# Making 20 of 24 adaLN chunks inside retention instead of in a stage ahead of the first norm

## The edit

A function `first_norm` takes the place of the conditioning stage and of the first norm. It makes four chunks with plain float32 products straight from the loaded weights, spreads the rows over 128 partitions with products of a selecting matrix (two partitions deep), and goes on as the norm did. The other 20 chunks are made in retention, five a head: DVE multiplies each of eight slices of 128 rows by its silu column and sums them, for two conditioning vectors, in 16 operations of 128x512; PE sums over the partitions with two products; DVE adds the bias; GpSimd's queue loads the bias and writes the row out. The weights come in quarters of 512 KB, in a ring of two. To make room, the output of retention goes out tile by tile from a ring of two, and the table `rel` is loaded into `decay` for each head instead of being kept. After retention the semaphores are recycled, with a barrier.

```diff
@@ conditioning is replaced by first_norm @@
+OPENING = 2 * D
+CHUNKS = [(0, n) for n in range(OPENING, 6 * D, NC)] + [(1, n) for n in range(0, 6 * D, NC)]
+
+
+def first_norm(k, ident, silu, norm_w, x_sb, x_dram, hT, hT_lo, prefetch):
...
+            for n, c in enumerate(order):
+                sp.dma_start(ada[:, c], w[:, :, c * NC:(c + 1) * NC]).then_inc(ada_in[c], 16)
+                if n == 0:
+                    sp.dma_start(rows[:], a["ada_b"][0, 0:OPENING].partition_broadcast(2)).then_inc(bias_in, 16)
+                    sp.dma_start(gain[:], norm_w.partition_broadcast(P)).then_inc(gain_in, 16)
+                    sp.dma_start(x_sb[:, 0:TC], x_dram[0].rearrange("b (t p) d -> p (b t) d", p=P)).then_inc(x_in[0], 16)
+                if n == 1:
+                    sp.dma_start(x_sb[:, TC:T], x_dram[1].rearrange("b (t p) d -> p (b t) d", p=P)).then_inc(x_in[1], 16)
+            for dst, src in prefetch:
+                sp.dma_start(dst, src).then_inc(prefetched, 16)
+            sp.wait_ge(prefetched, 16 * len(prefetch))
...
+        def _(pe):
+            pe.wait_ge(silu_ready, 1)
+            for c in order:
+                pe.wait_ge(ada_in[c], 16)
+                for kk in range(KD):
+                    mm = pe.matmul(bank[0:2, c], silu[:, kk, :], ada[:, c, kk], start=(kk == 0), stop=(kk == KD - 1))
+                mm.then_inc(product, 1)
+            pe.wait_ge(select_ready, 2)
+            for n, c in enumerate(order):
+                pe.wait_ge(rows_ready, n + 1 if c >= 2 else 4)
+                for s in range(2):
+                    out = bank[:, 4 + 2 * s + c - 2] if c >= 2 else bank[:, 2 * s + c]
+                    mm = pe.matmul(out, select[:, s], rows[:, c * NC:(c + 1) * NC], start=True, stop=True)
+                mm.then_inc(scale_spread if c >= 2 else shift_spread, 1)
...
+            for s in range(2):
+                dve.tensor_copy(select[:, s], ident[0:2, s:s + 1].broadcast_to([2, P])).then_inc(select_ready, 1)
             dve.wait_ge(bias_in, 16)
-            last = depth * groups - 1
-            with dve.Fori(0, last) as g:
-                for j in range(RING):
-                    split(g + (j + 1) // RING, (j + 1) % RING)
-                    add_bias(g, j)
-            for j in range(RING):
-                if j + 1 < RING:
-                    split(last, j + 1)
-                add_bias(last, j)
+            for n, c in enumerate(order[0:2]):
+                dve.wait_ge(product, n + 1)
+                dve.tensor_tensor(rows[:, c * NC:(c + 1) * NC], bank[0:2, c], rows[:, c * NC:(c + 1) * NC], ALU.add).then_inc(rows_ready, 1)
+            dve.wait_ge(squares, T)
+            dve.tensor_scalar(mse[:], ms[:], 1.0 / D, EPS, ALU.mult, ALU.add).then_inc(ms_ready, 1)
+            for n, c in enumerate(order[2:4]):
+                dve.wait_ge(product, n + 3)
+                dve.tensor_tensor(rows[:, c * NC:(c + 1) * NC], bank[0:2, c], rows[:, c * NC:(c + 1) * NC], ALU.add).then_inc(rows_ready, 1)
+            dve.wait_ge(root_ready, 1)
+            dve.reciprocal(rinv[:], root[:]).then_inc(rinv_ready, 1)
+            dve.wait_ge(gain_in, 16)
+            for half in range(2):
+                dve.wait_ge(scale_spread, half + 1)
+                at = slice(half * NC, (half + 1) * NC)
+                for s in range(2):
+                    dve.scalar_tensor_tensor(scale[:, s, at], bank[:, 4 + 2 * s + half], 1.0, gain[:, at], ALU.add, ALU.mult).then_inc(scale_ready, 1)
+            dve.wait_ge(rinv_ready, 1)
+            dve.wait_ge(scale_ready, 4)
+            for t in range(T):
+                s = int(t >= TC)
+                if t >= 2:
+                    dve.wait_ge(h_turned, t - 1)
+                dve.scalar_tensor_tensor(h[:, t % 2], x_sb[:, t], rinv[:, t:t + 1], scale[:, s], ALU.mult, ALU.mult).then_inc(scaled, 1)
+                dve.wait_ge(scaled, t + 1)
+                if t == 0:
+                    dve.wait_ge(shift_ready, 4)
+                dve.tensor_tensor(h[:, t % 2], h[:, t % 2], shift[:, s], ALU.add).then_inc(h_ready, 1)
...
@@ retention @@
-        oT = k.sb(ctx, "oT", [P, 4, T * P])
+        oT = k.sb(ctx, "oT", [P, 2, 4, P])
+        ada = k.sb(ctx, "ada", [P, 2, 2, NC])
+        partial = k.sb(ctx, "partial", [P, 2, NC])
+        mod_rows = k.sb(ctx, "mod_rows", [2, NC])
+        select = k.sb(ctx, "select", [P, 2, 2])
...
+        PER_HEAD = len(CHUNKS) // H
+        FIRST = 1
+        QUARTERS = 4
+        OPS = KD * 2
...
+            def load_ada(c):
+                layer, col = CHUNKS[c]
+                w = a["ada_w"][layer].rearrange("(p k) n -> p k n", k=KD)
+                for q in range(QUARTERS):
+                    n = QUARTERS * c + q
+                    if n >= 2:
+                        sp.wait_ge(ada_step, OPS // QUARTERS * (n - 1))
+                    sp.dma_start(ada[:, q % 2], w[:, 2 * q:2 * q + 2, col:col + NC]).then_inc(ada_in[q % 2], 16)
+
+            for h in range(H):
+                for piece in range(2 if h == 0 else 0, PIECES):
                     load(h, piece)
-            sp.wait_ge(oT_out, 16 * (H + T))
+                    if piece >= FIRST + 4:
+                        load_ada(PER_HEAD * h + piece - FIRST - 4)
+                    elif piece < 2:
+                        load_ada(PER_HEAD * h - 2 + piece)
+            for c in range(len(CHUNKS) - 2, len(CHUNKS)):
+                load_ada(c)
+
+        @block.gpsimd
+        def _(pool):
+            for c, (layer, col) in enumerate(CHUNKS):
+                if c % PER_HEAD == 0:
+                    h = c // PER_HEAD
+                    if h:
+                        pool.wait_ge(probs_ready, T * h + 1)
+                    pool.dma_start(decay[:], k.c["ret_rel"].rearrange("p (s n) -> p s n", s=2)).then_inc(rel_in, 16)
+                if c:
+                    pool.wait_ge(mod_out, 16 * c)
+                pool.dma_start(mod_rows[:], a["ada_b"][layer, col:col + NC].partition_broadcast(2)).then_inc(bias_in, 16)
+                pool.wait_ge(mod_ready, c + 2)
+                pool.dma_start(mod_dram[:, layer, col:col + NC], mod_rows[:]).then_inc(mod_out, 16)
+            pool.wait_ge(mod_out, 16 * len(CHUNKS))
...
+            def sum_partitions(h, piece):
+                c = PER_HEAD * h + piece - FIRST - 2
+                pe.wait_ge(ada_step, OPS * (c + 1))
+                pe.wait_ge(mod_ready, c + 1)
+                for s in range(2):
+                    mm = pe.matmul(bank[0:2, 0], select[:, s], partial[:, s], start=(s == 0), stop=(s == 1))
+                mm.then_inc(summed, 1)
+
+            pe.wait_ge(select_ready, 4)
...
+                            if piece >= FIRST + 2 and t == 1:
+                                sum_partitions(h, piece)
                 pe.wait_ge(qkT_ready, QU * (h + 1))
                 pe.wait_ge(vg_read, VG * (h + 1))
                 pe.wait_ge(qk_read, QU * (h + 1))
+                pe.wait_ge(mod_ready, PER_HEAD * (h + 1) + 1)
...
+                    act.wait_ge(oT_out[i % 2], 16 * (T // 2 * h + i // 2 + 1))
+                    act.activation(oT[:, i % 2], turn_ps[i % 2].rearrange("p (d n) -> p d n", d=4), ACT.Copy).then_inc(oT_ready, 1)
 
                 def write_out(i):
                     act.wait_ge(oT_ready, T * h + i + 1 + 1)
-                    at = slice(i * P, (i + 1) * P)
-                    act.dma_start(oT_dram[h][:, :, at], oT[:, :, at]).then_inc(oT_out, 16)
+                    act.dma_start(oT_dram[bass.ds(h, 1)].rearrange("o p d n -> p (o d) n")[:, :, i * P:(i + 1) * P],
+                                  oT[:, i % 2]).then_inc(oT_out[i % 2], 16)
 
...
+            def weigh_ada(h, piece):
+                c = PER_HEAD * h + piece - FIRST
+                dve.wait_ge(summed, c + 1)
+                for q in range(QUARTERS):
+                    dve.wait_ge(ada_in[q % 2], 16 * (QUARTERS // 2 * c + q // 2 + 1))
+                    for kk in range(2 * q, 2 * q + 2):
+                        for s in range(2):
+                            n = OPS * c + 2 * kk + s
+                            if kk == 0:
+                                dve.tensor_scalar(partial[:, s], ada[:, q % 2, kk % 2], silu[:, kk, s:s + 1], None, ALU.mult).then_inc(ada_step, 1)
+                            else:
+                                dve.wait_ge(ada_step, n - 1)
+                                dve.scalar_tensor_tensor(partial[:, s], ada[:, q % 2, kk % 2], silu[:, kk, s:s + 1], partial[:, s],
+                                                         ALU.mult, ALU.add).then_inc(ada_step, 1)
+
+            def add_bias(h, piece):
+                c = PER_HEAD * h + piece - FIRST - 1
+                dve.wait_ge(bias_in, 16 * (c + 1))
+                dve.wait_ge(summed, c + 2)
+                dve.tensor_tensor(mod_rows[:], bank[0:2, 0], mod_rows[:], ALU.add).then_inc(mod_ready, 1)
...
                         split(piece % 2, PIECES * h + piece + 2)
+                    if FIRST < piece <= FIRST + PER_HEAD:
```

(150 more changed lines are left out.)

1 line of the change is left out of this document (removed).

## The program it belongs to

```python
for i in range(DEPTH):                      # DEPTH = 2, D_MODEL = 1024
    mod_l = (jax.nn.silu(c) @ ada_w[i] + ada_b[i])[:, None, :]          # ada_w (2, 1024, 6144)
    mod_c = (jax.nn.silu(c_ctx) @ ada_w[i] + ada_b[i])[None, None, :]
    sh_ml, sc_ml, g_ml, sh_fl, sc_fl, g_fl = jnp.split(mod_l, 6, axis=-1)
    sh_mc, sc_mc, g_mc, sh_fc, sc_fc, g_fc = jnp.split(mod_c, 6, axis=-1)
    h_l = modulate(rmsnorm(x, norm_mix[i]), sh_ml, sc_ml)               # x (1, 512, 1024)
    h_c = modulate(rmsnorm(ctx, norm_mix[i]), sh_mc, sc_mc)             # ctx (1, 256, 1024)
    if i % N_MIXERS == 0:
        out_l, out_c = retention_mixer(h_l, h_c, ret_w_in[j], ...)      # h @ w_in (1024, 8192), 4 heads
    else:
        out_l, out_c = mla_mixer(h_l, h_c, ...)
    x = x + g_ml * out_l
    ...                                     # a mixture of experts, modulated and gated in the same way
```

## The kernel as it stood

| what | before |
|---|---|
| time, median of 3 runs | 3555.95 us (3554.2 to 3560.2) |
| profiled execution | 3554.54 us, its span 3552.8 us |
| busy in the span | PE 3011.2 us (85%), DVE 2093.6 us (59%), ACT 1664.7 us (47%), POOL 975.9 us (27%) |
| DMA in the span | 735.21 MB, mean 207 GB/s |
| loads of adaLN weights (ring) | 24 of 2048 KB, 10.7 us from issue to landing |
| loads of retention weights (w) | 32 of 1024 KB, 5.8 us from issue to landing |

### One profiled run, no edit

One profiled execution on the slowest core, in us unless ns is written; L12 is line 12 of the kernel. 1 busy time (PEld: TensorE's weight loads), 2 busy tenths in 40 slices (PEclk: granted clock), 3 DMA queues, 4 the chain that ended last, 5 costly groups with the idle time before them and its releaser, 6 DMA issues. The chain is left out here.

```text
span 3552.8 us, 43767 instructions
## 1 busy us (share of the span) xinstructions
PE 3011.2 (85%) x15207; PEld 2292.8 (65%) x15207; DVE 2093.6 (59%) x2123; ACT 1664.7 (47%) x1794; POOL 975.9 (27%) x788
## 2 busy tenths in 40 slices
PE   7859999999979778999999963778878599999992
PEld 2259697887948636877777852434445388777771
DVE  6741323222133357988888868342234599888896
ACT  5432222221221106878777851213321388778781
POOL 0000000000000053466655533222300434556550
PEclk9979999999989688999999986888987799999996
DMA  8742121121023309999999967100012599999995
GB/s 313 255 148 60 43 60 36 55 60 43 25 97 134 118 2 361 402 379 379 387 389 374 398 264 291 51 5 0 0 53 88 204 381 372 360 374 372 358 357 229
DMA packets 193034, 735.21 MB, mean 207 GB/s; under 512 B 35030, under 2 KB 73128, under 8 KB 133416
## 3 DMA queue, kind: packets, MB, share of 16 engines
q1 hardware_dynamic: 141948, 634.24, 47.8%
q0 software_dynamic: 44032, 84.06, 6.2%
q10 hardware_dynamic: 6960, 15.57, 1.1%
HBM read 711.32 MB, written 89.52 MB: 225 GB/s over the span
## 5 line engine op out<-in xcount | busy, mean ns | idle before, releaser
L1325 DVE TENSOR_TENSOR gu_lo<-raw_gu,gu_hi 128x2048 fp32r<-128x2048 f32 x288 | 660.0, 2292 | 111.7 <-ACT gu_hi L1267 109.6
L1267 ACT ACTIVATE gu_hi<-raw_gu 128x2048 fp32r<-128x2048 f32 x288 | 551.9, 1917 | 254.2 <-DMA raw_gu<-in_exp_w_gu 253.9
L80 PE MATMUL bank<-gu_hi,xT_hi 128*128 128x512 f32 x1152 | 468.6, 407 | 6.2 <-DVE gu_lo L1325 6.1
L82 PE MATMUL bank<-gu_hi,xT_lo 128*128 128x512 f32 x1152 | 455.6, 396 | 0.0
L81 PE MATMUL bank<-gu_lo,xT_hi 128*128 128x512 f32 x1152 | 454.5, 395 | 0.0
L80 PE MATMUL bank<-w_hi,hT_hi 128*128 128x256 f32 x1536 | 437.1, 285 | 17.1 <-issue 10.0
L81 PE MATMUL bank<-w_lo,hT_hi 128*128 128x256 f32 x1536 | 432.0, 281 | 0.0
L82 PE MATMUL bank<-w_hi,hT_lo 128*128 128x256 f32 x1536 | 431.9, 281 | 0.0
L879 POOL MEMSET nowhere<- 128x224 uint32 (+1 forms) x2 | 0.5, 272 | 1354.0 <-POOLq L192 1354.0
L1162 POOL DMA_INDIRECT rows<-h,from_row x144 | 322.3, 2238 | 122.5 <-POOL from_row L1159 120.8
L1329 DVE TENSOR_TENSOR down_lo<-raw_down,down_hi 128x2048 fp32r<-128x2048 f32 x144 | 330.1, 2293 | 39.6 <-ACT down_hi L1271 27.8
(11 more groups left out here) (293 smaller groups left out, 5401.2 us busy)
## 6 DMA issues: line engine op xcount, KB each, us to landing
raw_gu<-in_exp_w_gu SPq DMA_DIRECT2D x288, 1024.0 KB, 15.3
raw_down<-in_exp_w_down SPq DMA_DIRECT2D x144, 1024.0 KB, 14.6
ring<-in_ada_w SPq DMA_DIRECT2D x24, 2048.0 KB, 10.7
picked<-y SPq DMA_DIRECT2D x20, 2048.0 KB, 13.4
w<-in_ret_w_in SPq DMA_DIRECT2D x32, 1024.0 KB, 5.8
raw_wo<-in_ret_w_o SPq DMA_DIRECT2D x8, 1024.0 KB, 5.4
raw_oT<-oT SPq DMA_DIRECT2D x4, 1536.0 KB, 7.9
h<-h SPq DMA_DIRECT2D x10, 512.0 KB, 2.6
```

The source lines that it names most:

```text
L80: pe.matmul(out, hi, w_hi, start=first, stop=False)
L82: return pe.matmul(out, lo, w_hi, start=False, stop=final)
L1267: act.activation(gu_hi[:, j, s * HK:(s + 1) * HK], raw_gu[:, j, s], ACT.Copy).then_inc(gu_hi_ready[s], 1)
L1325: dve.tensor_tensor(gu_lo[:, j, at], raw_gu[:, j, s], gu_hi[:, j, at].bitcast(F32), ALU.subtract).then_inc(gu_ready[s], 1)
```

## Forecast, written ahead of the run

The prediction took a serial opening, then PE, to bound the kernel, with DVE's cycle in series in retention. It summed 3556 - 145 + 36 + 30 + 3 = 3480 us, set to 3475 for overlapping quarters, range 3440 to 3512 us.

## On the chip

The edit hardly moved the run time (-0.3%).

The changed kernel took 3544.34 us, median of 20 runs (3533.28 to 3555.59), against 3555.47 us for the kernel before, median of 20 runs (3547.7 to 3566.59). The ratio is 0.997 with a 95% interval of 0.9961 to 0.9979: it is faster by 11 us, where the prediction had 80.

A forecast was written before the change was run, and what follows sets the result against it.

The forecast's parts named there:

- the mechanism that was named for the loss: In retention, a chunk's first quarter is queued behind the next weight piece, whose load waits for DVE's split.
- shorter opening: Before retention: with 20 chunks removed, projections should start near 82 us instead of about 227 us, 145 us gained.
- waits of PE for the sums, and what they bring: In retention: DVE's slower cycle makes PE wait beyond the products, 30 us in all.
- products on PE: In retention: 40 added float32 products of 512 columns, 0.89 us per value-product half, 36 us in all.
- barrier after retention: After retention: the added barrier costs 3 us.
- the less severe end: In retention: four chunks a head cost 2 to 4 us each, 8 to 15 us a head, entered as 30 us.
- DVE's cycle: In retention: split 2.3 us, loads about 6, sums 11.1, ring about 1, in series: 20 to 21 us.
- 18.4: In retention: PE's cycle for one weight piece with its products, given as 16.6 plus 1.8 us.
- the falling clock: In retention: stalls of 5 to 6 us a chunk halve PE's clock, another 200 us, giving 3680 us; slower had chance 0.03.

## Looking back

### Why the prediction was wrong

The forecast was 3475 us (3440 to 3512), 80 us faster; 11 us were measured. The direction was right, and so was the mechanism that was named for the loss, a load queued behind one that waits; what it costs was put at less than half. Its sum, term by term:

| term | forecast | measured |
|---|---|---|
| shorter opening | -145 | -138.5 |
| waits of PE for the sums, and what they bring | +30 | +71.9 |
| products on PE | +36 | +40.0 |
| retention with no chunks in it, against its old time | not foreseen | +16.2 |
| barrier after retention | +3 | +0.8 |
| sum | -76 | -9.6 |

The trace's own difference is 9.4 us (3552.8 less 3543.4), that of the medians 11.

**The main cause.** The opening's gain was real: the first retention weight is split at 88.3 us instead of 226.7. Retention gave 128.1 of those 138.5 us back, and the largest part, 71.9 us, is the order of the loads. The first quarter of each adaLN chunk (512 KB of its 2 MB) was issued behind a weight piece of retention (1 MB) whose own load waits for DVE's split. DVE therefore stood idle for 8.0 us ahead of 18 of the 20 chunks, its cycle became 22 us, and PE, which needs about 19 us for a piece with its products, waited for it: 50.3 us in 18 waits. With only the first two quarters issued ahead of the weight piece, the same work on every engine, the kernel took 3474.99 us, retention was 73.0 us shorter and PE no longer waited for a sum.

**The step that failed** is the size of that wait: "8 to 15 us a head beyond the products, say 30 us in all by the less severe end". It came to 71.9 us. Three things were wrong in it.

- About 6 us were taken for both loads to land, from 5.8 us of a weight piece alone. In head 0, 8.3 to 9.1 us passed from the split's end to the first sum. The Trainium skill, "DMA: Bandwidth & Descriptors", section "Queues, rings and completion order", says that each DMA engine consumes a ring's descriptors in order; the trace agrees: in one cycle the weight piece, issued first, landed at 167.1 us and the quarter at 168.5, 8.0 us after its issue, where a quarter takes 3.8 us as the median. So DVE's cycle was 22.1 to 22.7 us, not 20 to 21. PE's was longer too, 19.3 us with the two quarters first and not 18.4, which took a part of that back.
- The step from the cycles to the waits has no source. 20 to 21 us less 18.4 is 1.6 to 2.6 us a chunk, yet 2 to 4 were written; 8 to 15 us a head is 32 to 60 over four heads, yet 30 were entered. The waits alone, 50.3 us or 2.8 each, lie inside that range, above the end that was chosen.
- The waits were counted as waiting alone. They also slowed the clock: the granted clock of retention was 0.96 against 0.98, the products took 51.9 us busy against 37.6 in a kernel that makes the same products but has no loads and no sums, and the projections 1325.4 us against 1317.0 (the groups of the three passes added). By the two retentions as a whole PE was busy 21.2 us longer and idle 50.7 us longer, together the 71.9. The prediction named the falling clock only as a way to lose 200 us, and gave it nothing in the sum.

With the measured waits in place of the 30 us the sum would have been 3500 us. The rest of the miss is the slower clock, the 16.2 us below, 6.5 us of the opening and 4 us of the products.

**The products** were forecast well, from the value products' 0.89 us: 36 us against 40.0, measured by making them alone (one run each with and without them), of which 37.6 are busy.

**The 16 us** were no step of the prediction. With the chunks left out whole, retention was still 819.0 us instead of 802.8. The kernel before slows by as much (817.9 us) when nothing but an unused tile of 64 B per partition is put ahead of the tiles of retention, with the same count of matmuls in 20 us as the kernel without chunks (169 instead of 174, at full clock). Its time as a whole grew by 7 us. The same tile added to the kernel that issues the two quarters first moved the pace the other way, from 169 to 171, and won back only 7 of the 16. So the place of the tiles moves the pace in both kernels, and the pace accounts for the 16 (PE was 15.6 us busier, with one matmul more); that the place alone made these 16 is not shown, and the tile-by-tile store and the table load for each head are not cleared.

**The opening** was to start retention 145 us earlier, and did so 138.5 us earlier. In the changed kernel PE worked on its four chunks from 12.7 us on, and the granted clock was 0.83 from 20 to 40 us and 0.82 from 40 to 60, where it was 1.00 in most of the old conditioning; the products of four chunks were reckoned as covered by their loads. In the other kernels with this opening the split came at 85.0 to 89.1 us. The few us weren't taken apart further.

**The barrier** cost 0.8 us: from DVE's last sum of retention to its first split of the output weights it is 13.7 us, against 12.9 before.

### What to carry to other kernels

Work moved into an engine's idle time is paid for by its cycle, not by its busy time: write the cycle down with every transfer that can only be issued once the engine has done something, and compare it with the cycle of the engine that sets the pace. In a queue that issues in program order, a load that is ready to go must not stand behind one that waits; here two quarters a chunk, issued earlier, were worth 69 us. If a busy engine's matmuls slow down at full clock after a change that didn't touch them, compare how many fit into 20 us and look at where their operands lie.

### What the runs showed of the hardware that was not expected

The place of tiles in SBUF moved PE's pace by 3%: projection matmuls (128x128 weights, 256 columns) came 0.117 us apart before and 0.120 us with 64 B more ahead of their tiles (174 and 169 in 20 us), at the same granted clock of 1.00. In the kernel that issues the two quarters first the same 64 B made them faster, 171 in 20 us instead of 169. The Trainium skill, "Advanced Engine Details and Errata", section "SBUF Cachelines", says that accesses within a line of 16 bytes run at full performance; a shift by 64 B leaves every address at its place within such a line, so by this alone no change would be expected, and the measurement shows one. The reason stays open.

A standstill of PE of 4.3 us was followed by 6 us in which it executed 26 matmuls, two products among them, at a granted clock of 0.72; the same kind of window without a standstill holds 40, at 1.00. Over the 18 waits, 50.3 us, PE was busy 21.2 us longer than in the kernel that makes the products alone, so the waits cost some four tenths of their length again.
